# The norm in front of the experts and the routing in one block

## What was changed

The norm's block is gone: its steps are issued in the block of the mixture. The routing products run over the feature blocks in the order in which these are copied, each waiting for its own block, and accumulate in another bank. The filler behind them grows from 6 to 11 fills, that behind the count products from 1 to 4, and the 2 fills in front of the gather go. On ScalarE the first split part (`token_h`) follows the copies to `xT`. On VectorE the second (`token_l`) moves behind the choice of experts; the places of the first four experts come before the weights of the experts, and those of the other twelve between two pairs of copies in the sparse form.

```diff
--- before.py
+++ after.py
@@ -1682,12 +1682,12 @@
                       256 ** -0.5, False, (blk(4), blk(5)))
             transpose_all([(o, xT)])
             project(2, residual=ALPHA, row_src=(d["ln_g"][3 * layer + 1], d["ln_b"][3 * layer + 1]))
-            norm("ln", *ln_cols(3 * layer + 1))
 
         def mixture(layer, gain, shift, store=None):
 
             row_src = (d["ln_g"][3 * layer + 2], d["ln_b"][3 * layer + 2])
-            scale_bias, unscaled[:] = list(unscaled), []
+            scale_bias, unscaled[:] = list(unscaled) + [True], []
+            own_norm = Norm("ln", gain, shift, h, False)
             close_part()
             space = ExitStack()
             opened[0] += 1
@@ -1724,6 +1724,9 @@
             moe_i = moe_at.index(j0)
             steps = EU // EPG
 
+            def turned_rows(k):
+                return bank(k // 2)[:, (k % 2) * SEQ:(k % 2 + 1) * SEQ]
+
             def sw_at(n):
 
                 return n % UQ in (0, 4)
@@ -1739,7 +1742,7 @@
             with new_block() as block:
                 got, mm, e_in, e_out = sig("small_loaded"), sig("product_ready"), sig("max_ready"), sig("exps_ready")
                 chosen, placed, known, high = sig("experts_chosen"), sig("tokens_placed"), sig("overflow_known"), sig("tokens_high")
-                low = sig("tokens_low")
+                low, from_act, from_dve = sig("tokens_low"), sig("x_from_act"), sig("x_from_dve")
                 gu, dn, summed, scaled, rows_in = sig("gate_up_done"), sig("down_done"), sig("experts_summed"), sig("rows_scaled"), sig("rows_loaded")
 
 
@@ -1747,6 +1750,7 @@
                     "rows_turned", "input_made", "weight_rows_ready", "weight_rows_copied", "dense_gate_active", "gate_weighted", "dense_hidden"))
 
 
+                placed_late = sig(f"late_placed{layer}")
                 first_out, x_act, x_dve, put_weighted, aside_done, aside_out, silu_done, hid_made, hid_turned, hid_ready, y_copied = (sig(f"{x}{layer}") for x in (
                     "first_gathered", "first_copied_act", "first_copied_dve", "places_weighted", "aside_done", "aside_copied", "silu_done",
                     "expert_hidden_made", "hidden_turned", "hidden_copied", "outputs_copied"))
@@ -1798,12 +1802,16 @@
 
                 @block.tensor
                 def _(pe):
-                    for t in range(T):
-                        for k in range(KD):
-                            last = pe.matmul(bank(0)[:, t * ROUTE:(t + 1) * ROUTE], xT[:, k, t * P:(t + 1) * P], col("route", (layer * KD + k) * ROUTE, ROUTE),
-                                             start=(k == 0), stop=(k == KD - 1))
+                    fill(pe, 3)
+                    norm_pe(pe, own_norm, turned_rows, {1: 2, 3: 2, 5: 2, 7: 2})
+                    for n, (k, copied, count) in enumerate([(0, from_act, 1), (2, from_dve, 1), (1, from_act, 2), (3, from_dve, 2),
+                                                            (4, from_act, 3), (6, from_dve, 3), (5, from_act, 4), (7, from_dve, 4)]):
+                        pe.wait_ge(copied.sem, copied.at(count))
+                        for t in range(T):
+                            last = pe.matmul(bank(4)[:, t * ROUTE:(t + 1) * ROUTE], xT[:, k, t * P:(t + 1) * P], col("route", (layer * KD + k) * ROUTE, ROUTE),
+                                             start=(n == 0 and t == 0), stop=(n == KD - 1), skip_group_check=True)
                     last.then_inc(mm.up(), 1)
-                    fill(pe, 6)
+                    fill(pe, 11)
 
                     pe.wait_ge(got.sem, got.at(48))
                     pe.wait_ge(chosen.sem, chosen.at(1))
@@ -1814,7 +1822,7 @@
                         pe.matmul(bank(1)[:, o:o + n], a, s1, start=True, stop=False)
                         last = pe.matmul(bank(1)[:, o:o + n], ones, s0, start=False, stop=True)
                     last.then_inc(mm.up(), 1)
-                    fill(pe, 1)
+                    fill(pe, 4)
 
                     def dense():
 
@@ -1931,7 +1939,7 @@
                                             last = pe.matmul(bank(3)[c * SLOTS_E:(c + 1) * SLOTS_E, at:at + P], put_w[:, t * D + e * SLOTS_E:t * D + (e + 1) * SLOTS_E], ident[:],
                                                              start=True, stop=True, skip_group_check=True)
                             else:
-                                pe.wait_ge(placed.sem, placed.at(2))
+                                pe.wait_ge(placed_late.sem, placed_late.at(1))
                                 k0 = {1: 0, 2: 2, 5: 4, 6: 6}[u]
                                 for k in (k0, k0 + 1):
                                     last = gather(3, q + 1, k, k - k0)
@@ -1944,7 +1952,6 @@
                                 last = pe.transpose(bank(1)[:, f * SLOTS_E:(f + 1) * SLOTS_E], hid_tok[up, f * P:(f + 1) * P], ident[up, up])
                             last.then_inc(hid_turned.up(), 1)
 
-                        fill(pe, 2)
                         pe.wait_ge(low.sem, low.at(T))
                         pe.wait_ge(placed.sem, placed.at(1))
                         for k in range(KD):
@@ -1965,7 +1972,13 @@
 
                 @block.scalar
                 def _(act):
+                    norm_act(act, own_norm)
+                    tp, halves_in = sig("transposed"), [sig("normed_dve"), sig("normed_act")]
+                    for k in (0, 1, 4, 5):
+                        act.wait_ge(tp.sem, tp.at((k | 1) + 1))
+                        act.activation(xT[:, k, :], turned_rows(k), ACT.Identity, bias=shift[:, k:k + 1], scale=gain[:, k:k + 1]).then_inc(from_act.up(), 1)
                     for t in range(T):
+                        act.wait_ge(halves_in[t].sem, halves_in[t].at(2))
                         act.copy(parts_h[0][:, t, :], h[:, t, :]).then_inc(high.up(), 1)
                     act.wait_ge(e_in.sem, e_in.at(1))
                     act.activation(gexp, gexp, ACT.Exp).then_inc(e_out.up(), 1)
@@ -2043,12 +2056,14 @@
                         step(dve.tensor_reduce(kmx, key, AX, ALU.max))
                         step(dve.tensor_tensor(onehot, key, w4(kmx), ALU.is_equal))
 
-                    for t in range(T):
-                        dve.wait_ge(high.sem, high.at(t + 1))
-                        dve.tensor_tensor(parts_h[1][:, t, :], h[:, t, :], parts_h[0][:, t, :].bitcast(F32), ALU.subtract).then_inc(low.up(), 1)
+                    norm_dve(dve, own_norm)
+                    tp = sig("transposed")
+                    for k in (2, 3, 6, 7):
+                        dve.wait_ge(tp.sem, tp.at((k | 1) + 1))
+                        dve.tensor_scalar(xT[:, k, :], turned_rows(k), gain[:, k:k + 1], shift[:, k:k + 1], ALU.mult, ALU.add).then_inc(from_dve.up(), 1)
                     dve.wait_ge(mm.sem, mm.at(1))
                     dve.wait_ge(got.sem, got.at(48))
-                    step(dve.tensor_tensor(lg, bank(0)[:, 0:T * ROUTE].rearrange("p (t n) -> p t n", t=T), bias.rearrange("p (o n) -> p o n", o=1).broadcast_to([P, T, ROUTE]), ALU.add))
+                    step(dve.tensor_tensor(lg, bank(4)[:, 0:T * ROUTE].rearrange("p (t n) -> p t n", t=T), bias.rearrange("p (o n) -> p o n", o=1).broadcast_to([P, T, ROUTE]), ALU.add))
                     first_max(lg[:, :, 0:4], gmx, gsel)
                     dve.tensor_tensor(gexp, lg[:, :, 0:4], w4(gmx), ALU.subtract).then_inc(e_in.up(), 1)
                     for t in range(T):
@@ -2065,6 +2080,24 @@
                         g = gsel[:, t, :].rearrange("p (g o) -> p g o", o=1).broadcast_to([P, 4, 4])
                         ins = dve.tensor_tensor(sel[:, t], tmp[:, t:t + 1, :].broadcast_to([P, 4, 4]), g, ALU.mult)
                     ins.then_inc(chosen.up(), 1)
+                    for t in range(T):
+                        dve.wait_ge(high.sem, high.at(t + 1))
+                        dve.tensor_tensor(parts_h[1][:, t, :], h[:, t, :], parts_h[0][:, t, :].bitcast(F32), ALU.subtract).then_inc(low.up(), 1)
+
+                    dve.wait_ge(mm.sem, mm.at(2))
+                    step(dve.tensor_reduce(stat[:, 0:1], bank(1)[:, T * N_EXPERTS:(T + 1) * N_EXPERTS], AX, ALU.max))
+                    dve.tensor_scalar(overflow[:], stat[:, 0:1], float(SLOTS_E), None, ALU.is_gt).then_inc(known.up(), 1)
+                    step(dve.scalar_tensor_tensor(place, bank(1)[:, 0:T * N_EXPERTS], 1.0, w[:, 224:256], ALU.add, ALU.mult))
+                    put4, put_w4 = [x.rearrange("p (t e s) -> p t e s", t=T, e=N_EXPERTS) for x in (put, put_w)]
+
+                    def by_expert(x, es):
+                        return x.rearrange("p (t e o) -> p t e o", t=T, o=1)[:, :, es, :].broadcast_to([P, T, es.stop - es.start, SLOTS_E])
+                    EARLY, LATE = slice(0, 4), slice(4, N_EXPERTS)
+
+                    def put_places(es_, done):
+                        number = slot_no.rearrange("p (a b s) -> p a b s", a=1, b=1).broadcast_to([P, T, es_.stop - es_.start, SLOTS_E])
```

(19 more changed lines are left out.)

## The program it belongs to

```python
def second_block(...):
    for i in range(DEPTH):                       # DEPTH = 2
        ...
        h = layer_norm(alpha * h + memory_cross_attention(h, mem_k, mem_v, xa_w_q[i], xa_w_out[i]),
                       ln_g[i, 1], ln_b[i, 1])
        h = layer_norm(alpha * h + hierarchical_moe(h, ...), ln_g[i, 2], ln_b[i, 2])

def hierarchical_moe(x, w_group, b_group, w_expert, b_expert, w_gate, w_up, w_down):
    ...
    g_logits = (t @ w_group + b_group).astype(jnp.float32)
    g_sel = jnp.argmax(g_logits, axis=-1)
    g_gate = jnp.max(jax.nn.softmax(g_logits, axis=-1), axis=-1, keepdims=True)
    e_logits = (t @ w_expert + b_expert).astype(jnp.float32).reshape(n_tok, N_GROUPS, EXPERTS_PER_GROUP)
    e_logits = e_logits[jnp.arange(n_tok), g_sel]
    top_val, top_idx = lax.top_k(e_logits, EXPERT_TOP_K)
    top_w = jax.nn.softmax(top_val, axis=-1) * g_gate
    expert_id = g_sel[:, None] * EXPERTS_PER_GROUP + top_idx
    combine = jnp.sum(jax.nn.one_hot(expert_id, N_EXPERTS, dtype=jnp.float32) * top_w[..., None], axis=1).astype(t.dtype)
    y = jnp.zeros_like(t)
    for e in range(N_EXPERTS):                   # N_EXPERTS = 16
        hid = jax.nn.silu(t @ w_gate[e]) * (t @ w_up[e])
        y = y + combine[:, e:e + 1] * (hid @ w_down[e])
    return y.reshape(bsz, seq, dm)
```

## The kernel as it stood

| | before |
|---|---|
| time, median of 3 runs (lowest to highest) | 1969.65 us (1968.75 to 1970.87) |
| the profiled execution: its time, its span | 1965.09 us, 1963.3 us |
| TensorE busy, share of the span | 1829.6 us, 93% |
| VectorE busy, ScalarE busy | 936.0 us, 726.8 us |
| mean granted clock of TensorE | 0.97 |
| first mixture, from the norm's start to the first units (1195 to 1232 us): TensorE busy, granted clock, DMA share | 33.49 us, 0.91, 0.32 |
| the same in the second mixture (1690 to 1727 us) | 34.92 us, 0.86, 0.31 |
| first expert loop, 1232 to 1455 us: TensorE busy, granted clock, DMA share | 221.84 us, 1.00, 1.00 |
| second expert loop, 1727 to 1950 us | 221.84 us, 1.00, 0.93 |

### Profiler output for the unedited kernel

The page is one execution under the profiler, slowest core; times in us unless marked ns, Lnnn a source line. Parts: engine busy times, 40 slices in busy tenths (PEclk is TensorE's granted clock), DMA queues, the critical chain, the costliest instruction groups (busy, mean ns, idle before and its releaser), DMA issues. The chain is left out here.

```text
span 1963.3 us, 31081 instructions
## 1 busy us (share of the span) xinstructions
PE 1829.6 (93%) x13108; PEld 1417.8 (72%) x13108; DVE 936.0 (48%) x1881; ACT 726.8 (37%) x1341; POOL 0.2 (0%) x4
## 2 busy tenths in 40 slices
PE   7999999999999789998999989999988898999997
PEld 5778999885799589997787777555544687855553
DVE  6566665512767656656557656011123665611102
ACT  4454444203343354444545543111122454411111
POOL 0000000000000000000000000000000000000000
PEclk9999999999899799998999999999998999899999
DMA  7503444243000434532450333999972133399994
GB/s 294 214 1 129 193 193 150 88 182 113 23 3 3 178 121 193 193 137 98 156 209 2 112 146 138 415 426 424 425 301 86 44 108 150 133 391 424 424 425 178
DMA packets 33983, 374.36 MB, mean 191 GB/s; under 512 B 4896, under 2 KB 6048, under 8 KB 9264
## 3 DMA queue, kind: packets, MB, share of 16 engines
q1 hardware_dynamic: 30688, 363.89, 46.4%
q10 hardware_dynamic: 3152, 8.42, 1.3%
HBM read 371.25 MB, written 1.05 MB: 190 GB/s over the span
## 5 line engine op out<-in xcount | busy, mean ns | idle before, releaser
L1892 PE MATMUL ps<-ring,arena 128*64 128x256 f32 x2048 | 235.1, 382 | 0.0
L510 ACT CAST w_h<-ring 128x512 fp32r<-128x512 f32 x256 | 156.9, 621 | 155.1 <-PE ps L518 139.6
L513 DVE TENSOR_TENSOR w_l<-ring,w_h 128x512 fp32r<-128x512 f32 x256 | 172.0, 690 | 87.2 <-ACT w_h L510 85.0
L518 PE MATMUL ps<-ffn_x_h,ffn_w_h 128*128 128x256 f32 x704 | 201.3, 286 | 10.1 <-DVE ffn_w_l L513 9.8
L148 PE MATMUL ps<-ident 128*128 128x256 f32 x620 | 167.2, 412 | 37.9 <-PEq L838 8.1
L518 PE MATMUL ps<-ffn_x_l,ffn_w_h 128*128 128x256 f32 x704 | 200.3, 284 | 0.0
L518 PE MATMUL ps<-ffn_x_h,ffn_w_l 128*128 128x256 f32 x704 | 200.2, 284 | 0.0
L1892 PEld LDWEIGHTS ps<-ring,arena 128*64 128x64 f32 x2048 | 141.4, 137 | 69.1
L518 PE MATMUL ps<-w_h,x_h 128*128 128x512 f32 x416 | 164.0, 394 | 5.5 <-DVE w_l L513 5.5
L148 PEld LDWEIGHTS ps<-ident 128*128 128x128 f32 x620 | 120.2, 205 | 64.9 <-issue 49.8
L513 DVE TENSOR_TENSOR ffn_w_l<-ring,ffn_w_h 128x1024 fp32r<-128x1024 f32 x132 | 155.5, 1221 | 22.2 <-ACT ffn_w_h L510 22.2
(11 more groups left out here) (343 smaller groups left out, 2973.5 us busy)
## 6 DMA issues: line engine op xcount, KB each, us to landing
ring<-in_w_moe SPq DMA_DIRECT2D x64, 2048.0 KB, 11.2
ring<-in_w_proj SPq DMA_DIRECT2D x38, 2048.0 KB, 8.2
ring<-in_w_ffn SPq DMA_DIRECT2D x22, 3072.0 KB, 10.3
ring<-in_w_moe SPq DMA_DIRECT2D x64, 1024.0 KB, 11.3
rows<-in_ln_g ACTq DMA_DIRECT2D x6, 512.0 KB, 3.6
rows<-in_ln_b ACTq DMA_DIRECT2D x6, 512.0 KB, 5.3
ring<-in_w_lora SPq DMA_DIRECT2D x1, 2560.0 KB, 9.3
ring<-in_w_b_in SPq DMA_DIRECT2D x1, 2496.0 KB, 9.5
```

The costliest lines, as they stand in the source:

```text
L510: act.copy(high, x).then_inc(ready.up(), 1)
L513: return dve.tensor_tensor(low, x, high.bitcast(F32), ALU.subtract)
L518: last = pe.matmul(out, a[x], b[y], start=start and n == 0, stop=stop and n == 2, skip_group_check=True)
L1892: last = pe.matmul(bank(0)[g * SLOTS_E:(g + 1) * SLOTS_E, 0:2 * P], x[:, k, e * SLOTS_E:(e + 1) * SLOTS_E], wg[:, g, k, :], start=(k == 0) ...
```

## A guess before measuring

The prediction took a serial chain from norm to gather, run once per mixture, as the bound; about 2.6 us won at full clock plus 1.5 to 2 us in the other mixture gave 4.4 us: 1965.2 us, range 1961.5 to 1969.5.

## Measured

About level: a run takes 0.41% less time than it did.

| | before | after |
|---|---|---|
| median of 16 runs each (lowest to highest) | 1970.01 us (1962.88 to 1997.3) | 1960.91 us (1956.9 to 1965.89) |
| ratio of the two, 95% interval | | 0.9959 (0.9949 to 0.9970) |
| the profiled execution: time, span | 1965.09 us, 1963.3 us | 1956.9 us, 1955.1 us |

The kernel is faster by 0.41%, or 8.1 us of 1970. The highest run of before was a disturbed one, and the ratio leaves it out.

The account below looks back on a forecast made before the run.

Parts of the forecast that it names:

- a microsecond won in front of the loops is one of the kernel, twice: Serial chain before each mixture's expert loop: the loop starts when the chain ends, so savings there count fully, in both mixtures.
- the routing products start 2.3 us earlier: Routing products, fed block by block behind the transposes: begin near 1200.5 instead of 1202.84, end near 1204.2 instead of 1206.56.
- dropping the filler in front of the gather brings 0.7 us: Between the first placing step, over near 1215.3, and the gather at 1216.56: dropping the filler there credited with 0.7 us.
- the moved split costs up to 0.6 us: VectorE's row split, 2.36 us, moved behind the choice of experts: costs up to 0.6 us where the count products are quick.
- the late placing and the weighted places cost up to 0.3 us inside the expert loops: Late placing and weighted places, put in between later steps: cost at most 0.3 us.
- 22 passes fit the choice in a mixture with full clock and start the count products some 3 us late in one with the low clock: Eleven fills behind the routing products: fit VectorE's 4.6 us at full clock; 9.3 us at low clock, count products 3 us late.
- more filler may on the other hand keep the clock up under the count products and the gather: TensorE behind the added filler: the clock may stay up under count products and gather; no size given.
- The sum itself: Whole kernel: about 2.6 us won in a full-clock mixture, some 1.5 to 2 us in the other, 4.4 us together.
- strongest way to a slower kernel: Low clock under filler in both mixtures, four more fills behind the count products delaying the branch: 1971.5 us; slower by over 0.2%: 0.06.

## Afterwards

### Why the prediction was right in its direction and short in its size

The main cause of the measured outcome: the change shortens a serial stretch of TensorE and VectorE in front of each of the two expert loops (from the norm's row statistics to the first product of the first expert unit) from 24.28 and 24.64 us to 20.20 and 20.21 us, 8.5 us in sum, and the loops behind it pass that on. It does so in two ways: the routing products start earlier, and TensorE's granted clock is no longer low under the count products and the gather (the products that collect the tokens of the first four experts), in front of which no filler stands any more. Filler is products whose result nobody reads. Summed over both mixtures, the routing products start 4.6 us earlier and are done 1.3 us sooner behind their start, the count products start 3.3 us later behind the choice of experts, they are done 1.6 us sooner, the wait from there to the gather is 2.5 us shorter, and the gather itself 1.8 us.

Leaving out parts of the change shows how much hangs on which. With the old filler put back in the changed kernel (6 fills behind the routing products, 1 behind the count products, 2 in front of the gather), the stretches took 22.77 and 22.88 us, so that 3.3 us of the 8.5 us were left, and the kernel's ratio was 0.9979 (0.9958 to 1.0000) instead of 0.9959 (0.9949 to 0.9970). The routing products still started 4.6 us earlier in sum, but the clock fell to 0.5 in front of the gather, which took 6.0 and 6.1 us instead of 4.0 and 4.1. The other 5.2 us hang on the filler: the two fills in front of the gather, put back alone, cost 1.7 us of them at the full clock, and the rest goes with the clock. The share depends on the order in which the parts are added: the new filler alone in the kernel before gave 2.94 us in the first mixture and 0.39 us in the second, also 3.3 us, which leaves 5.2 us for the merge.

The prediction forecast 1965.2 us, a gain of 4.4 us; measured were 8.1 us by the ratio (1961.6 us, counted from 1969.65), just inside the lower end of its range of 1961.5 to 1969.5 us. The bare median, 1960.91 us, lies 0.6 us below it. Point by point:

- That a microsecond won in front of the loops is one of the kernel, twice: right. From the first unit of the second mixture to the end, both kernels take 247.34 us.
- That the routing products start 2.3 us earlier: right. They started 5.74 us behind the row statistics and start at 3.43 us now. The products themselves take 3.7 us in both mixtures; before, they took 4.86 us in the second, in which the clock fell inside them. That brought 1.2 us more there, which the sum had left out.
- That dropping the filler in front of the gather brings 0.7 us: right in kind, small in size. With these two fills put back alone the stretch was 0.87 us longer in each mixture, at the full clock, and in the kernel before the clock was low as well. The wait from VectorE's first step behind the count products (the overflow step) to the gather was 2.91 and 2.58 us; now it is 1.52 and 1.43 us, 1.4 and 1.15 us less. I had also taken half of 2.36 us for the first placing step, which takes 0.69 us. Rows that merge two instructions hide such a difference.
- That the moved split costs up to 0.6 us: it cost nothing, since the filler ended after it mattered. With VectorE's old order put back the stretches were 20.25 and 20.20 us and the kernel's ratio 0.9956. So moving the row split and the weights brings nothing here. With 7 fills in place of 11 behind the routing products the split is the last to end, and there its place can matter.
- That the late placing and the weighted places cost up to 0.3 us inside the expert loops: not seen. From the first unit to the end of the span both kernels take 247.34 us in the second mixture. The first loop took 239.21 us instead of 239.00; with VectorE's old order put back it took 238.99 us, with 1 fill behind the count products and the late placing in its new place 239.20 us. If there is a cost, it is 0.2 us in the first loop.
- That 22 passes fit the choice in a mixture with full clock and start the count products some 3 us late in one with the low clock: half right. With the new filler alone, 22 passes did end with the choice in the mixture with the full clock. In the changed kernel the clock fell under the filler in both mixtures, but for some 3 us and not for the 7 us that I had assumed; the 22 passes took 6.68 us, and the count products started 2.05 and 2.03 us behind the choice instead of 0.41 and 0.42 us, a loss of 1.6 us each.
- That more filler may on the other hand keep the clock up under the count products and the gather: this was said and given no price, and it is the step that failed. The count products with the steps up to the overflow step went from 2.36 and 1.65 us to 1.22 us, and the gather from 4.82 and 5.11 us to 4.02 and 4.12 us. That is 1.9 us in the first mixture and 1.4 us in the second, 3.4 us that the sum had at nothing, while the forecast was 4.1 us short in the two stretches (8.5 - 4.4).
- The sum itself does not follow from its terms. A start of the count products some 3 us late, set against 2.6 us won, leaves nothing in the mixture with the low clock, and yet I counted 1.5 to 2 us for it. By its own terms the forecast would have been near 2.6 us, further from the 8.1 us measured; that 4.4 us came closer is luck.

The prediction's strongest way to a slower kernel (1971.5 us), low clock under the filler in both mixtures, came true in its condition and not in its outcome. It counted the clock's cost under the filler and not what the same low stretch had cost elsewhere before: in the kernel before, the clock was low under work in both mixtures as well. The four fills behind the count products did not delay the branch either; with one instead of four the stretches were 20.17 and 20.00 us.

What lowered the clock, as far as rows show it: in the kernel before, first mixture, TensorE idled for 2.04 us, and the clock was at 0.51 in the stretch behind it. In the changed kernel it fell to 0.5 with no idle time at all, around the end of 3.7 us of thin products (20 moving columns) and under the filler right behind them. There the thin products follow 2.0 us of transposes without a gap; in the kernel before, filler and a block boundary stand between the two. Whether the transposes have a part in the fall was not tried. The Trainium skill, TensorE: Matmul & The Clock Gate, Part 1, says that "the default state is throttled, and activity releases the throttle"; the fall behind the idle time agrees with it, and the other fall shows that an engine that is busy in every row can still lose the clock.

What stays open is what decides whether the clock falls a second time, in front of the gather. With the old filler in the changed kernel it did, behind 1.69 us of idle time; with 11 fills behind the routing products, 1 behind the count products and none in front of the gather it did not, behind 1.02 us. The length of the idle time alone does not settle it, since in the kernel before, second mixture, the clock fell to 0.50 behind 1.09 us. The filler ahead of the count products differs between these cases (12 passes against 22), and so does the place of the first low stretch. Six fills behind the routing products without the two in front of the gather were not tried.

### What to carry to other kernels

Look at what lies under a stretch of low TensorE clock. Under filler that runs beside another engine's chain it costs nothing, as long as the filler still ends before the chain does; under the products that the next step waits for it costs time (here the gather took 6.0 us instead of 4.0 us). Filler must end before the work behind it is due, and this at the low clock too: here 14 passes did, and with 22 the count products came 1.6 us later in each mixture. And price what a low stretch costs in the kernel before, before counting what it may cost after.

### What was unexpected of the hardware

- The granted clock fell while TensorE was busy without a gap: behind 3.7 us of products with 20 moving columns it was at 0.56 in the first 1.9 us behind them in the first mixture of the changed kernel and at 0.50 soon behind them in the second, and it was back at 1.00 some 3 us after its fall. In the kernel before it fell inside the same products in the second mixture (4.86 us instead of 3.76 us) and neither inside nor right behind them in the first.
- In the changed kernel with the old filler, 1.69 us of idle time in front of the gather went with a fall to 0.5, which made a gather of 4.0 us one of 6.0 us; in the kernel before a fall went with 1.09 us of idle time. With one fill instead of four behind the count products of the changed kernel TensorE was busy for only 0.49 of 1.44 us, and the clock stayed at 1.00.
- Four passes of filler in front of a gather cost 0.87 us at the full clock, although nobody reads their result: the gather started only behind them.
